# Sliding-window attention of a two-layer decoder step: one unit for the 16-row tail block, a unit's steps two apart, convolution taps moved

**Profile.** How to read it: one execution, slowest core, us unless ns; L and a number is a source line. 1 busy time by engine, 2 the same in 40 slices (tenths; PEclk the granted TensorE clock), 3 DMA queues, 4 the chain that set the end, 5 groups by cost and what they waited for, 6 DMA issues and landing times.

```text
span 1030.9 us, 19596 instructions
## 1 busy us (share of the span) xinstructions
PE 997.8 (97%) x7902; PEld 961.1 (93%) x7902; DVE 771.1 (75%) x1467; ACT 571.5 (55%) x1081; POOL 41.1 (4%) x59
## 2 busy tenths in 40 slices
PE   6999999999999999999999999999999999999997
PEld 5989889998999999999989998899889999999997
DVE  5587898887877877765575879979769877887563
ACT  4545466656755656553354465556655655665542
POOL 0020000021000000000000200000300000000000
PEclk9998999999999999999999999999989999999998
DMA  9844535656455766555577655464655667566552
GB/s 245 196 128 109 141 105 143 166 151 188 152 153 163 221 195 174 173 158 170 152 192 164 162 117 142 109 180 115 192 165 164 174 164 245 172 179 178 173 172 76
DMA packets 318659, 167.92 MB, mean 163 GB/s; under 512 B 25294, under 2 KB 317502, under 8 KB 318506
## 3 DMA queue, kind: packets, MB, share of 16 engines
q1 hardware_dynamic: 318426, 165.87, 58.2%
q10 hardware_dynamic: 144, 0.80, 0.2%
HBM read 160.12 MB, written 9.71 MB: 165 GB/s over the span
## 4 chain that ended last, share of the span: by engine, by line
PE 79%; DVE 8%; ACT 5%; DMA 5%; issue 3%; SPq 1%; DVEq 0%
PE ps_tile L962 16%; PE ps_tile L963 16%; PE ps_tile L964 16%; PE work L962 7%; PE work L964 7%; PE work L963 7%; DMA w_raw<-in_w_in 2%; DVE w_lo L1877 2%; ACT w_hi L1379 2%; DMA w_raw<-in_w_ffn_up 1%; ACT scores L1535 1%; DVE prod L1969 1%; PE work L1089 1%; DVE uc L2022 1%; PE work L1180 1%
## 5 line engine op out<-in xcount | busy, mean ns | idle before, releaser
L1877 DVE TENSOR_TENSOR w_lo<-w_raw,w_hi 128x1024 fp32r<-128x1024 f32 (+1 forms) x288 | 344.1, 1201 | 102.3 <-ACT w_hi L1379 101.7
L1379 ACT ACTIVATE w_hi<-w_raw 128x1024 fp32r<-128x1024 f32 (+1 forms) x288 | 295.8, 1029 | 151.0 <-DMA w_raw<-in_w_in 66.0
L962 PE MATMUL ps_tile<-h_hi,w_hi 128*128 128x280 f32 (+2 forms) x944 | 283.2, 300 | 0.9 <-DVE h_lo L1922 0.8
L963 PE MATMUL ps_tile<-h_lo,w_hi 128*128 128x280 f32 (+2 forms) x944 | 275.9, 292 | 0.0
L964 PE MATMUL ps_tile<-h_hi,w_lo 128*128 128x280 f32 (+2 forms) x944 | 275.6, 292 | 0.0
L962 PEld LDWEIGHTS ps_tile<-h_hi,w_hi 128*128 128x128 f32 (+1 forms) x944 | 178.9, 190 | 7.6 <-issue 5.0
L963 PEld LDWEIGHTS ps_tile<-h_lo,w_hi 128*128 128x128 f32 (+1 forms) x944 | 178.6, 189 | 1.2
L964 PEld LDWEIGHTS ps_tile<-h_hi,w_lo 128*128 128x128 f32 (+1 forms) x944 | 178.4, 189 | 0.6
L2022 DVE SCALAR_TENSOR_TENSOR uc<-u_pad,vec,uc 128x272 f32<-128x272 f32 x240 | 108.0, 507 | 0.1
L962 PE MATMUL ps_tile<-xg_hi,w_hi 128*128 128x280 f32 (+2 forms) x368 | 106.5, 289 | 0.3 <-DVE w_lo L1877 0.3
L964 PE MATMUL ps_tile<-xg_hi,w_lo 128*128 128x280 f32 (+2 forms) x368 | 106.0, 288 | 0.0
(11 more groups left out here) (383 smaller groups left out, 1821.8 us busy)
## 6 DMA issues: line engine op xcount, KB each, us to landing
w_raw<-in_w_in SPq DMA_DIRECT2D x98, 512.0 KB, 4.0
w_raw<-in_w_ffn_gate SPq DMA_DIRECT2D x44, 512.0 KB, 3.9
w_raw<-in_w_ffn_up SPq DMA_DIRECT2D x44, 512.0 KB, 3.9
w_raw<-in_w_ffn_down SPq DMA_DIRECT2D x32, 512.0 KB, 3.6
w_raw<-in_w_out SPq DMA_DIRECT2D x16, 512.0 KB, 3.6
w_raw<-in_w_ffn_down SPq DMA_DIRECT2D x14, 384.0 KB, 3.1
w_raw<-in_w_in SPq DMA_DIRECT2D x20, 256.0 KB, 3.5
c_head<-in_state_mlstm_c SPq DMA_DIRECT2D x8, 512.0 KB, 5.1
```

The costliest lines, as they stand in the source:

```text
L962: mm(out, hi[:, k, :], a_hi[:, k0 + k, f:T], start=first, stop=False, skip_group_check=True)
L963: mm(out, hi[:, k, :], a_lo[:, k0 + k, f:T], start=False, stop=False, skip_group_check=True)
L1379: go(h, r, ACT.Copy).then_inc(w_hi_ready, 1)
L1877: tt(lo, r, h.bitcast(F32), ALU.subtract).then_inc(w_split[n % SLOTS], 1)
```

**Starting point.**

| what | value |
|---|---|
| median of three runs | 1035.5 us (1031.73 to 1038.42) |
| the profiled execution | 1032.82 us, span 1030.9 us |
| TensorE matmul busy | 997.8 us, 97% |
| VectorE busy | 771.1 us, 75% |
| ScalarE busy | 571.5 us, 55% |
| split of a weight piece on VectorE (w_lo), 288 times | 1201 ns each |
| split of a weight piece on ScalarE (w_hi), 288 times | 1029 ns each |
| a tap of the convolution on VectorE (uc), 240 times | 507 ns each |
| chain that ended last: PE, DVE, ACT, DMA | 79%, 8%, 5%, 5% |

**Reference program.**

```python
# 272 prompt tokens (16 learned + 256) and 8 sample tokens share the weights; two layers:
h = rmsnorm(x, w['norm1_g'])
(q_m, k_m, v_m, i_pre, f_pre, o_pre, glu_a, glu_b, q_a, k_a, v_a, g_pre) = split_cols(h @ w['w_in'])
y_a = (jax.nn.sigmoid(o_pre) * mlstm(q_m, k_m, v_m, i_pre, f_pre)) @ w['w_mlstm_out']
u = glu_a * jax.nn.sigmoid(glu_b)
uc, conv_new = causal_dwconv(u, conv_buf, w['w_dconv'], w['b_dconv'])     # 31 taps, 512 channels
y_b = jax.nn.silu(layernorm(uc, w['ln_conv_g'], w['ln_conv_b'])) @ w['w_conv_out']
# attention: 8 query heads of 64, 2 key heads, window of 128, a sink per head
s = jnp.einsum('bnqgrd,bnkgd->bngrqk', qg, k) * (d ** -0.5)
s = jnp.where(mask, s, -jnp.inf)
mx = jnp.maximum(s.max(axis=-1), sk)
p = jnp.exp(s - mx[..., None])
den = p.sum(axis=-1) + jnp.exp(sk - mx)
o = jnp.einsum('bngrqk,bnkgd->bnqgrd', p / den[..., None], v)
y_c = oa @ w['w_attn_out']
x = x + (g_a * y_a + g_b * y_b + g_c * y_c) @ w['w_out']
x = x + (jax.nn.silu(causal_dwconv(h2 @ w['w_ffn_gate'])) * (h2 @ w['w_ffn_up'])) @ w['w_ffn_down']
```

**Modification.** The two units of the last block become one: the 16 queries of all eight heads are laid side by side in a 128x128 tile with zeros where a head belongs to the other key group, so that one product gives all 128 rows of scores against 144 keys. Mask, sink and maximum then work on 128 rows, and two turns of 128x128 and four value products follow. GpSimd builds that tile and clears the rows past the end of the values, at step 14. Turns stand two steps after the scores and values four; the scores of a unit share a step with the turns of the one before and the values of the one before that. Fewer taps stand in steps 23 to 29, more in steps 31 to 36, and five instead of six in 43 to 48. Some turns are merged: the last rows of the convolution for prompt and samples, the values of the prompt, which are now stored from the rows kept for attention. Two small sample products become turns. Squaring the centred convolution moves from step 50 to 51, and the isolation of the forget gate from step 15 to 16. Two gate tiles more are done in the sweep that a table load opens.

```diff
-UNITS = [(blk, pair) for blk in range(3) for pair in range(2)]
+UNITS = [(0, 0), (0, 1), (1, 0), (1, 1)]
+TAIL = len(UNITS)
+TAIL_Q, TAIL_K = BLOCKS[2][0], BLOCKS[2][0] - WINDOW
+TAIL_KEYS = NP - TAIL_K
 CONV_FROM, CONV_TO = 8, 49
-BUSY = {10: 2, 14: 0, 15: 0, 16: 3, 17: 1, 18: 1, 19: 0, 20: 1, 37: 5, 38: 5, 39: 0, 40: 3, 41: 1, 42: 5,
-        **{n: 6 for n in range(43, 49)}, **{n: 2 for n in range(21, 37, 2)}}
+BUSY = {10: 2, 14: 0, 15: 0, 16: 3, 17: 1, 18: 1, 19: 0, 20: 1, 39: 0, 40: 3, 41: 1, 42: 5,
+        21: 2, 22: 2, 23: 1, 24: 3, 25: 1, 26: 3, 27: 1, 28: 3, 29: 2,
+        **{n: 5 for n in range(31, 39)}, **{n: 5 for n in range(43, 49)}}
 TAPS_AT = [BUSY.get(n, 4) if CONV_FROM <= n < CONV_TO else 0 for n in range(N_PIECES)]
-SCORES_AT = [21 + 2 * u for u in range(6)]
-TURN_AT = [s + 3 for s in SCORES_AT]
-VALUES_AT = [s + 5 for s in SCORES_AT]
+SCORES_AT = [22 + 2 * u for u in range(TAIL + 1)]
+TURN_AT = [s + 2 for s in SCORES_AT]
+VALUES_AT = [s + 4 for s in SCORES_AT]
+BLOCK_AT = [VALUES_AT[1] + 1, VALUES_AT[3] + 1, VALUES_AT[TAIL] + 1]
...
-GATES_1, GATES_2 = 34, ML_AT[-1]
+GATES_1, GATES_2 = SCORES_AT[TAIL] + 2, ML_AT[-1]
-UNOPENED = [(16, 20), (12, 16), (0, 8)]
+UNOPENED = [(16, 18), (12, 16), (0, 8)]
...
+                def score_tail():
+                    pe.wait_ge(tail_ready, value("tail_ready", l, 4))
+                    mm(work[0][:, 0:TAIL_KEYS], q_tail[:, :], ka_t[:, TAIL_K:NP], start=True, stop=True).then_inc(scored, 1)
+
+                def turn_tail_probs():
+                    pe.wait_ge(unit_p, value("unit_p", l, 3 * TAIL + 3))
+                    pe.wait_ge(pt_ready, value("pt_ready", l, PT_THROUGH[TAIL - 1]))
+                    pe.wait_ge(tail_ready, value("tail_ready", l, 2))
+                    for i in range(2):
+                        m = turn(work[2 + i][:, 0:P], scores[:, TAIL % 2, i * P:(i + 1) * P], ident)
+                    m.then_inc(probs_turned, 1)
+
+                def values_tail():
+                    pe.wait_ge(pt_ready, value("pt_ready", l, PT_THROUGH[TAIL]))
+                    pe.wait_ge(att_lo_ready, value("att_lo_ready", l, 2))
+                    for i in range(2):
+                        for g, d in enumerate(GROUP_ROWS):
+                            m = mm(work[4][d, 0:R_A * N_META], va_rows[:, 1 + i, d],
+                                   probs_t[:, TAIL % 2, i * 512 + g * R_A * N_META:i * 512 + (g + 1) * R_A * N_META],
+                                   start=(i == 0), stop=(i == 1), skip_group_check=True)
+                            if i == 1:
+                                m.then_inc(pv_done, 1)
...
                     for c in range(KC):
-                        turn(work[0][0:HIST, c * P:(c + 1) * P], u_pad[:, c, NP:NP + HIST], ident)
-                        m = turn(work[3][0:NS, c * P:(c + 1) * P], u_new[:, c, :], ident)
+                        m = turn(work[0][0:HIST + NS, c * P:(c + 1) * P], u_pad[:, c, NP:HIST + T], ident)
...
                     turn(work[3][:, 0:P], ka_t[:, w0:NP], ident)
-                    turn(work[3][:, P:2 * P], va_t[:, w0:NP], ident)
...
-                    mm(work[2][0:64, 0:P], s_keys[:, :], ident, start=True, stop=True).then_inc(s_turned, 1)
+                    turn(work[2][0:64, 0:P], s_keys[:, :], ident).then_inc(s_turned, 1)
...
-                    mm(work[1][:, P:P + 64], s_rows[:, 0:P], ident[0:64, 0:64], start=True, stop=True)
+                    turn(work[1][:, P:P + 64], s_rows[:, 0:P], ident[0:64, 0:64])
...
-                    if n == 15:
+                    if n == 16:
                         move_f()
-                    if n == 16:
                         turn_kv()
...
+                def exp_tail():
+                    sm = unit_small[TAIL % 2]
+                    act.wait_ge(unit_max, value("unit_max", l, 4 * TAIL + 4))
+                    act.wait_ge(unit_p, value("unit_p", l, 3 * TAIL - 5))
+                    s = scores[:, TAIL % 2, 0:TAIL_KEYS]
+                    go(s, s, ACT.Exp, bias=sm[:, 4:5], accum_out=sm[:, 8:9]).then_inc(unit_exp, 1)
+                    go(sm[:, 12:13], sm[:, 12:13], ACT.Exp).then_inc(unit_exp, 1)
...
+                    if n == 51:
+                        square_conv()
...
-                    if n == 50:
-                        square_conv()
...
+                def lay_out_tail():
+
+                    pool.memset(q_tail[:, :], 0.0).then_inc(tail_ready, 1)
+                    pool.memset(va_rows[:, 2, :], 0.0).then_inc(tail_ready, 1)
+                    pool.wait_ge(roped, value("roped", l, 5))
+                    for g, d in enumerate(GROUP_ROWS):
+                        pool.wait_ge(tail_ready, value("tail_ready", l, 2 + g))
+                        pool.tensor_copy(q_tail[d, g * R_A * N_META:(g + 1) * R_A * N_META].rearrange("p (j q) -> p j q", j=R_A),
+                                         qa_t[d, :, TAIL_Q:NP]).then_inc(tail_ready, 1)
+                    pool.wait_ge(tail_ready, value("tail_ready", l, 4))
...
+                def softmax_tail_1():
+
+                    sm = unit_small[TAIL % 2]
+                    s = scores[:, TAIL % 2, 0:TAIL_KEYS]
+                    dve.wait_ge(scored, value("scored", l, 2 * TAIL + 1))
+                    dve.wait_ge(probs_turned, value("probs_turned", l, TAIL - 1))
+                    stt(s, work[0][:, 0:TAIL_KEYS], DH_A ** -0.5, con("tmask"), ALU.mult, ALU.add).then_inc(masked, 1)
+                    dve.wait_ge(masked, value("masked", l, MASKS_THROUGH[TAIL]))
+                    nc.vector.tensor_reduce(sm[:, 0:1], s, AX.X, ALU.max).then_inc(unit_max, 1)
```

More of the change, by code:

```diff
@@ L128, in constants @@
     part("amask")[:, P:] = np.where(k <= q, 0.0, -MASKED)
-    part("pmask")[:] = np.where(q <= k, 0.0, MASKED)
+    tq, tk = q % N_META, np.arange(P + N_META)[None, :]
+    part("tmask")[:] = np.where((tk >= tq) & (tk <= tq + P), 0.0, -MASKED)
     for h in range(NH_M):
@@ L269 @@
     SPLIT_THROUGH.append(_old + 1)
-MASKS_THROUGH = [2, 4, 6, 8, 10, 12]
-PT_THROUGH = [1, 2, 4, 6, 8, 10]
+MASKS_THROUGH = [2, 4, 6, 8, 9]
+PT_THROUGH = [1, 2, 4, 6, 8]
 STORES = 2 + 1 + 2 + 1 + NS
@@ L303, in program @@
         ffn_hist = sb("ffn_hist", [P, NS * 2 * KF])
-        small = sb("small", [P, 128])
+        small = sb("small", [P, 129])
         mask_r = sb("mask_r", [P, P + SOURCE_COLS], F32R)
@@ L375, in program @@
         v_pad = at("v_pad", [P, NH_M, 3, 32], zone["conv_lo"][0] + 96 * NH_M)
-        conv_rows = at("conv_rows", [HIST, C_CONV], zone["scores"][0])
-        conv_rows_s = at("conv_rows_s", [NS, C_CONV], zone["scores"][0] + C_CONV)
-        kv_rows = at("kv_rows", [P, 4 * P], zone["probs_t"][0])
+        conv_rows = at("conv_rows", [HIST + NS, C_CONV], zone["scores"][0])
+        kv_rows = at("kv_rows", [P, 3 * P], zone["probs_t"][0])
         o = zone["va_rows"][0]
@@ L442, in program @@
         samp_small = small[0:64, 112:120]
+        sink_t = small[:, 128:129]
+        q_tail = at("q_tail", [P, P], zone["ml_hi"][0] + 912)
         ps_tile = [ctx.enter_context(nc.psum_tensor(f"ps_tile{i}", [P, 512], F32)) for i in range(3)]
@@ L486, in program @@
         conv_stored = sem("conv_stored", 32)
-        kv_stored = sem("kv_stored", 64)
+        kv_stored = sem("kv_stored", 80)
         stored = sem("stored", 16 * STORES)
@@ L503, in program @@
         s_pv_done = sem("s_pv_done", 1)
-        scored = sem("scored", 12)
-        probs_turned = sem("probs_turned", 6)
-        pv_done = sem("pv_done", 12)
+        scored = sem("scored", 2 * TAIL + 1)
+        probs_turned = sem("probs_turned", TAIL + 1)
+        pv_done = sem("pv_done", 2 * TAIL + 2)
         ln_summed = sem("ln_summed", 2)
@@ L588, in program @@
         masked = sem("masked", MASKS_THROUGH[-1])
-        unit_max = sem("unit_max", 24)
-        unit_p = sem("unit_p", 18)
+        unit_max = sem("unit_max", 4 * TAIL + 4)
+        unit_p = sem("unit_p", 3 * TAIL + 3)
         att_lo_ready = sem("att_lo_ready", 3)
@@ L614, in program @@
         v_padded = sem("v_padded", 1)
-        rows_zero = sem("rows_zero", 2)
-        q_diagonal = sem("q_diagonal", 1)
+        q_diagonal = sem("q_diagonal", 3)
+        tail_ready = sem("tail_ready", 4)
         rope_cos = sem("rope_cos", 5)
@@ L714, in load_states @@
                                      .to_broadcast([H_A, NS, 1])).then_inc(tiny_in, 16)
+                        sp.dma_start(sink_t, attn_sinks[l].rearrange("(h a c) -> h a c", a=1, c=1)
+                                     .to_broadcast([H_A, N_META, 1])).then_inc(tiny_in, 16)
                 def shift_windows():
@@ L728, in load_c @@
                         sp.wait_ge(att_lo_ready, value("att_lo_ready", l, 3))
+                        sp.wait_ge(kv_stored, value("kv_stored", l, 80))
                     if h >= 2:
@@ L785, in stores_done @@
                     sp.wait_ge(c_stored[1], value("c_stored1", l, 32))
-                    sp.wait_ge(kv_stored, value("kv_stored", l, 64))
```

(92 more changed lines are left out.)

26 lines of the change are left out of this document (14 added, 12 removed).

**Estimate beforehand.** TensorE was taken as the limit in the attention stretch. 9 us less TensorE work over two layers, plus 1 to 2 us won net of new waits, gave 1025 us, range 1017 to 1034.

**Effect.** Slower: a run takes 1.2% more time than it did.

The changed kernel took 1047.38 us in the median of four runs (1043.46 to 1050.57), the kernel before 1033.68 us beside it: a ratio of 1.0124, 95% interval 1.0067 to 1.0181. The forecast was 1025 us and faster. The profiled execution took 1049.78 us with a span of 1048.0 us, against 1030.9 us before.

A forecast was written before the change was run, and what follows sets the result against it.

The forecast's parts named there:

- TensorE is the limit in the stretch, so every group taken from it comes off the end.: Attention stretch: TensorE bounds it, two projection steps taking 6.38 us, so every matmul group between them adds to the end.
- the tail unit: End of attention: one unit at 0.9 us replaces the last block's two at 4.7 us, saving 3.8 us a layer.
- squaring the convolution later: Squaring the convolution one step later was to free about 1 us a layer.
- The 9 us forecast for all TensorE work: Both layers: 3.8 us a layer from the last block plus 0.7 from fewer turns and cheaper sample turns.
- 1 to 2 us on top: Net of the new waits at the turns, 1 to 2 us of idle time was still to be won.
- A unit waits about 1.2 us, twice a layer.: Turn of a wide unit: VectorE needs 8.6 us from the scores' end, TensorE has 6.4 + 1.0 us of own work.
- Strongest way to slower: each turn waits for VectorE, the next softmax waits for the scores behind it, 1042 us.: Attention loop lags the weight splits by 3 to 4 us a unit, giving 1042 us; slower had chance 0.08.
- VectorE is relieved by eight taps.: Crowded attention steps: VectorE loses eight taps of 0.41 us each and gets them back where attention is over.

**Why the prediction was wrong.**

**The main cause.** The changed kernel is slower because the turn of a unit's probabilities was put into the same step in which VectorE scales them, and on VectorE that scaling stood behind the step's weight split. The split waits for ScalarE's half of it, ScalarE's half stands behind the unit's exponentials, and those stand behind a tile that TensorE finishes only at the end of the step before. (So it is for the second and third unit. The fourth was held by ScalarE's part of the attention output, which stands behind the exponentials too and for which VectorE idled 1.6 us; the first by a slow weight transfer.) TensorE waited 23.9 us at eight turns, 5.3 us at the longest, where the kernel before waited 0.6 us. With the scaling moved ahead of the split and nothing else touched, the waits were 6.1 us and the kernel took 1021.2 us against 1030.6 us for the kernel before (0.990, where the changed kernel is at 1.012). With the turns put back three steps behind the scores, it took 1023.4 us. With the shorter distance alone put into the kernel before, it took 1077.7 us.

What makes this possible is that an instruction whose inputs are ready waits for the one ahead of it. For the third unit the exponentials were done at 143.3 us. VectorE stood idle until ScalarE's split was there, split until 145.5, and only then touched the unit. The Trainium skill, "TensorE: Matmul & The Clock Gate", section "Architectural detail: the array is 16× 32×32, not 1× 128×128", says that the queues of ScalarE and VectorE are strictly first in, first out; the trace agrees.

**"TensorE is the limit in the stretch, so every group taken from it comes off the end."** Right only in part, once the waits are away. With the old distances and the new tail unit the kernel is 7.2 us faster (interval 4.9 to 9.4). But in the profiled execution of that kernel the two attention stretches are together only 4.2 us shorter than before, where the tail unit alone was to give 3.8 a layer, and 5.5 us come from elsewhere. There the wait of the mLSTM's state product for VectorE fell from 4.7 to 0.8 us; the forecast had 1 us a layer for squaring the convolution later. The tail unit was priced at 0.9 us a layer; in the trace its turns took 0.38 and its values 0.45, and its score product 0.48, partly at the low clock, against the 0.15 set for it. So 4.7 us became about 1.3, a saving of 3.4 and not 3.8 a layer. The 9 us forecast for all TensorE work, with 1 to 2 us on top, was too much by 3 to 4 us, and in that the total came nearer than its parts.

**"A unit waits about 1.2 us, twice a layer."** This is the step that failed. It summed VectorE's own work from the end of the scores, 8.6 us against TensorE's 7.4. The wait is set by a path that crosses to ScalarE and back and starts at a later event, the end of the next projection at 140.8: taking up the tile (0.3), exponentials 2.1, ScalarE's split 1.0, VectorE's split 1.2, the small operations 0.3, scaling 1.2, 6.3 us with the gaps. TensorE has only one projection step (3.1) and the values (0.6) to do in that time, 3.7 us. That gives 2.6 us, and 2.64 us was measured. Counted from the end of the scores as the forecast did, VectorE took 10.0 us and not 8.6 (137.0 to 147.0), and its idle 1.45 us before the split, put at nothing in the sum, is the difference; its own work was priced rightly. The page of the kernel before had the link that was missed: VectorE's splits stood idle 101.7 us in all for ScalarE's half, so whatever is queued behind a split on VectorE depends on ScalarE.

```profile
L1877 DVE TENSOR_TENSOR w_lo<-w_raw,w_hi 128x1024 fp32r<-128x1024 f32 (+1 forms) x288 | 344.1, 1201 | 102.3 <-ACT w_hi L1379 101.7
```

The sum also took two waits a layer for four, 4.8 us in all where 23.9 were measured. The narrow units wait as well, 5.3 us for the first, because the split ahead of its scaling waited for a weight transfer of 8.9 us; the kernel before has the same slow transfer (8.16 us), but its turn stood one step later and waited only 0.6 us for it.

**What was left out: the clock.** When TensorE has stood still at a turn, the granted clock is often at the lower of its levels (1.2 instead of 2.4 GHz) for the products behind it: they start 0.23 us apart instead of 0.13, and eight score products take 2.08 us instead of 1.13. It was so behind all four waits of the first layer; in the second, behind the waits of 5.0 and 2.3 us and not behind those of 1.85 and 2.75. In 110 to 180 us the mean granted clock was 0.88, from 1.00 (0.95 when the same kernel was profiled again). Twelve products without use ahead of each of the eight waits brought the changed kernel from 1044.1 to 1038.1 us on one chip, though the waits and the extra products together took nearly as long as the waits had (20.6 us and 22.4). The loss against the kernel with the old distances is 20 us (1.0124 less 0.9931, of some 1030 us). How it divides is an estimate from the profiled executions, with these lines for the old distances and for the changed kernel:

```profile
PE 989.6 (97%) x7784; PEld 956.9 (94%) x7784; DVE 761.4 (75%) x1439; ACT 564.8 (55%) x1045; POOL 44.1 (4%) x67
PE 995.8 (95%) x7784; PEld 961.9 (92%) x7784; DVE 761.7 (73%) x1439; ACT 564.7 (54%) x1045; POOL 44.6 (4%) x67
```

The spans are 1021.2 and 1048.0 us. TensorE was idle 20.6 us longer, the waits, and busy 6.2 us longer with the same number of instructions, the clock; in the other profiled execution of the changed kernel (1042.7 us) these are 17.6 and 3.9 us. So about a fifth to a quarter of the loss, 4 to 6 us, is the clock's. The Trainium skill, "TensorE: Matmul & The Clock Gate", section "HAM oscillation — how this bites in real kernels", describes such a loss, paid again at each tile that follows a wait; its example waits 3 to 5 us for a DMA. The runs agree on the loss, here behind waits of 1.7 to 5.3 us for VectorE, but not at each wait. The section "What's actually happening" of the same page puts the warm-up ramp below 1% of a typical kernel span; no run here times a single ramp, and the 6 us that the extra products won are 0.6%.

**"Strongest way to slower: each turn waits for VectorE, the next softmax waits for the scores behind it, 1042 us."** That is what happened, at about twice the price: 1042 us is 6.5 over the 1035.5 us that the forecast started from, and 13.7 us were measured (1047.4 against 1033.7). VectorE shows the second half of it: it waited 8.3 us in three places of the first layer for score products that stood behind a waiting turn. It was given a chance of 0.08, beside a sum in which each wait was 1.2 us; measured, the eight were 3.0 us on average.

**"VectorE is relieved by eight taps."** Not run alone, and no gain is to be seen in the stretch. With the old distances VectorE was 60.9 us busy in 110 to 180 us, as in the kernel before; in the changed kernel it was 44.0 us, because the stretch ran slower, and TensorE waited for it more. The busy share of an engine doesn't say when it delivers.

**What to carry to other kernels.**

When a consumer is moved closer to its producer in a step-ordered kernel, follow the queue of every engine between them, and count what stands ahead of the producing instruction, and what that waits for; busy shares and the work of one engine do not show it. Before giving such a link more steps, look whether the short urgent operation can stand ahead of the long patient one: here that alone took the kernel from 1.012 to 0.990 of the time before, and the weight split, four steps early, did not miss the time. Price new TensorE waits of 2 us or so with the low clock that may follow, not with their length alone: it followed six of the eight waits in one profiled execution of the changed kernel and five of eight in the other.

**What the runs showed of the hardware that was not expected.**

Waits of 1.7 to 2.6 us, in a stretch otherwise full of matmuls, were enough for the granted clock to be low behind them. The four waits of the first layer (5.3, 1.7, 2.6 and 2.3 us) were followed by projection products 0.23 us apart for about 4, 1, 2 and 2 us, and the score products ahead of those were slow as well. It is not the same at each wait: in the second layer waits of 1.85 and 2.75 us had products at full speed behind them, and with the scaling moved ahead of the split the clock was low once behind a wait of 1.2 us (0.83 in 140 to 150 us). Useless matmuls in those waits won 6 us.
